# Sliding-window attention inside a two-layer decoder step: ScalarE's order within a step, two weight splits moved to VectorE, and a three-block start of one output projection

**Profiler page.** One profiled execution on the slowest core, in us unless ns is written; L12 is line 12 of the kernel. 1 busy time (PEld: TensorE's weight loads), 2 busy tenths in 40 slices (PEclk: granted clock), 3 DMA queues, 4 the chain that ended last, 5 costly groups with the idle time before them and its releaser, 6 DMA issues.

```text
span 1919.5 us, 27509 instructions
## 1 busy us (share of the span) xinstructions
PE 1872.1 (98%) x10554; PEld 1711.2 (89%) x10554; DVE 1114.0 (58%) x1946; ACT 894.3 (47%) x1771; POOL 543.5 (28%) x547
## 2 busy tenths in 40 slices
PE   7989999999999999999999999999999999999997
PEld 5768887788989998899999989999998999999897
DVE  7975757657783427357743554693346469342734
ACT  6764435545573225346632344573225347432632
POOL 0121225733122123431211252122125222212531
PEclk9999999999999999999999999999999999999999
DMA  6667885377675764566767546776763676676365
GB/s 237 234 255 256 300 315 196 136 285 279 252 275 209 262 243 168 181 226 253 274 235 277 195 149 249 266 277 228 283 221 118 241 281 248 254 272 245 127 213 182
DMA packets 110481, 451.00 MB, mean 235 GB/s; under 512 B 14836, under 2 KB 55060, under 8 KB 66324
## 3 DMA queue, kind: packets, MB, share of 16 engines
q1 hardware_dynamic: 110352, 449.25, 65.0%
HBM read 362.69 MB, written 86.52 MB: 234 GB/s over the span
## 4 chain that ended last, share of the span: by engine, by line
PE 73%; DVE 13%; ACT 8%; DMA 3%; issue 2%; POOL 1%; SPq 0%; DVEq 0%; ACTq 0%
PE psum L1415 67%; ACT scores L875 2%; PE psum L1515 2%; DVE conv_out L1088 2%; DMA w_stage<-w_big 2%; PE psum L1483 2%; DVE gate_tanh L1140 1%; PE psum L1454 1%; DVE lru_or_o L1121 1%; PE psum L1497 1%; DVE resid L1157 1%; DVE gate_i L1105 1%; DVE inv_rms L1054 1%; PE psum L1427 1%; DMA w_split<-w_cache 1%
## 5 line engine op out<-in xcount | busy, mean ns | idle before, releaser
L1415 PE MATMUL psum<-b_hi,w_split 128*128 128x384 f32 (+2 forms) x2880 | 798.9, 352 | 6.2 <-POOL b_lo L676 3.4
L1415 PE MATMUL psum<-a_hi,w_split 128*128 128x384 f32 (+2 forms) x2560 | 722.4, 356 | 9.4 <-DVE a_lo L1048 6.9
L1415 PEld LDWEIGHTS psum<-b_hi,w_split 128*128 128x128 f32 x2880 | 529.8, 188 | 36.9 <-POOL b_lo L676 5.0
L1415 PEld LDWEIGHTS psum<-a_hi,w_split 128*128 128x128 f32 x2560 | 471.7, 188 | 43.4 <-issue 9.3
L1415 PE MATMUL psum<-b_lo,w_split 128*128 128x384 f32 (+2 forms) x1440 | 502.2, 349 | 0.0
L1415 PE MATMUL psum<-a_lo,w_split 128*128 128x384 f32 (+2 forms) x1280 | 446.7, 349 | 0.0
L655 POOL TENSOR_TENSOR square_sum<-square_sum,square 128x384 f32<-128x384 f32 (+2 forms) x139 | 154.2, 1109 | 541.9 <-ACT square L811 541.9
L1415 PEld LDWEIGHTS psum<-b_lo,w_split 128*128 128x128 f32 x1440 | 270.9, 188 | 11.8 <-issue 0.4
L1415 PEld LDWEIGHTS psum<-a_lo,w_split 128*128 128x128 f32 x1280 | 241.0, 188 | 18.2 <-issue 4.6
L811 ACT ACTIVATE square<-resid 128x384 f32<-128x384 f32 (+2 forms) x140 | 77.4, 553 | 265.2 <-DVE resid L1326 180.9
L665 POOL TENSOR_TENSOR gate_tanh<-gate_tanh,lru_or_o 128x384 f32<-128x384 f32 (+1 forms) x80 | 88.6, 1112 | 327.4 <-DVE gate_tanh L1140 326.9
(11 more groups left out here) (176 smaller groups left out, 2341.6 us busy)
## 6 DMA issues: line engine op xcount, KB each, us to landing
w_split<-w_cache SPq DMA_DIRECT2D x272, 1024.0 KB, 4.9
w_cache<-w_split SPq DMA_DIRECT2D x68, 1024.0 KB, 6.6
w_stage<-w_big SPq DMA_DIRECT2D x68, 512.0 KB, 5.5
w_split<-w_cache_small SPq DMA_DIRECT2D x64, 256.0 KB, 4.4
x_stage<-x SPq DMA_DIRECT2D x32, 192.0 KB, 5.5
resid<-x SPq DMA_DIRECT2D x4, 1536.0 KB, 10.5
y_out<-resid SPq DMA_DIRECT2D x3, 1536.0 KB, 10.3
w_cache_small<-w_split SPq DMA_DIRECT2D x16, 256.0 KB, 6.5
```

What stands on the lines that cost most here:

```text
L1415: ins = nc.tensor.matmul(bank(g, c), W[:, s, w, k, :], x[:, k, 0:tt], start=(k == 0 and n == 0), stop=(k == nk - 1 and n == 2))
```

**Timings so far.**

- median of 3 runs: 1922.39 us (1922.23 to 1924.47)
- the profiled execution: time, span: 1921.33 us, 1919.5 us
- TensorE matmuls (PE) busy: 1872.1 us, 98% of the span
- VectorE (DVE) / ScalarE (ACT) / GpSimd (POOL) busy: 1114.0 / 894.3 / 543.5 us
- mean granted TensorE clock: 0.995
- DMA, mean rate over the span: 235 GB/s

**Task.**

```python
def _sink_attention(q, k, v, dist, valid, sinks, slopes):
    s = jnp.einsum('...qkgd,...skd->...kgqs', q.astype(jnp.float32), k.astype(jnp.float32)) * (HEAD_DIM ** -0.5)
    s = s - slopes[:, :, None, None] * dist.astype(jnp.float32)
    s = jnp.where(valid, s, NEG_INF)
    sink_col = jnp.broadcast_to(sinks.astype(jnp.float32)[:, :, None, None], s.shape[:-1] + (1,))
    p = jax.nn.softmax(jnp.concatenate([s, sink_col], axis=-1), axis=-1)[..., :-1]
    return jnp.einsum('...kgqs,...skd->...qkgd', p, v.astype(jnp.float32))

def _mixer_b(u, kbuf, vbuf, w_in, sinks, w_out):
    proj = u @ w_in                      # 1024 -> q, k, v, gate
    ...
    return (o * jax.nn.silu(gate)) @ w_out, new_k, new_v
```

**Modification.** ScalarE's two copies of a step's turn are issued before the first unit's exponentials of the next step, instead of after them; the copy of the attention output stays between the two units' exponentials. In chunk 0 the low parts of the output blocks 1 and 2 are made by VectorE at the ends of attention steps 6 and 7, instead of by GpSimd. In chunk 1 (the one with samples) the output projection begins with three interleaved blocks instead of two.

```diff
+O_WIDE = 3
...
-GPSIMD_LOWS = range(G1 + AHEAD, O1 + AHEAD)
+GPSIMD_LOWS = range(G1 + AHEAD, G1 + AHEAD + 6)
...
# ScalarE, attention
                     after = steps[i + 1] if i + 1 < n else None
+                    if i < n:
+                        turned(g, i, steps[i])
                     if after == "samples":
                         exps(g, SAMPLE_EVENT, 0, SSC, SKEYS)
                     elif after is not None:
                         unit_exps(g, 2 * after)
-                    if i < n:
-                        turned(g, i, steps[i])
-                        if i and steps[i - 1] != "samples":
-                            o_tiles(g, steps[i - 1])
+                    if 0 < i < n and steps[i - 1] != "samples":
+                        o_tiles(g, steps[i - 1])
                     if after is not None and after != "samples":
                         unit_exps(g, 2 * after + 1)
...
# VectorE, attention
+                    if g == 0 and i < KT and G1 + i + AHEAD not in GPSIMD_LOWS:
+                        split_low(G1 + i + AHEAD)
...
# TensorE, output projection
                         a, b, o = (Bhi, Blo, "y0") if kind == "O" else (Ahi, Alo, "y1")
+                        wide = O_WIDE if kind == "o" and seqs_of(g) else 2
                         if m == 0:
                             for k0, k1 in ((0, KT - 2), (KT - 2, KT)):
                                 project(g, c, a, b, lo[o], k0, k1)
-                                project(g, c + 1, a, b, None, k0, k1)
-                        if m > 1:
+                                for n in range(1, wide):
+                                    project(g, c + n, a, b, None, k0, k1)
+                        if m >= wide:
                             project(g, c, a, b, None)
```

**Predicted.** The prediction took TensorE to bound the kernel, its matmuls busy 1872.1 of 1919.5 us, so only its waits could be won. Terms of 5 + 1 + 1.8 = 7.8 us gave 1914.6 us, range 1910.5 to 1919.5 us.

**After the run.** The edit saved 0.59% of the run time.

The changed kernel takes 1911.65 us (median of 6 runs, 1910.56 to 1915.49) against 1923.59 us for the kernel before on the same chip (6 runs): a ratio of 0.9941, 95% interval 0.9928 to 0.9954, that is 8.8 to 13.8 us faster. The profiled execution has a span of 1912.1 us at a granted clock of 0.994 (before: 1919.5 us at 0.995); at 1913.88 us it is one of the longer ones of its six.

What follows compares the result with a forecast made beforehand.

Steps and rivals of the forecast that it cites:

- Chunks 2 to 4, 5 us predicted: End of attention in chunks 2 to 4: TensorE's waits for GpSimd's masked probabilities, 5.5 us in all, would give 5 us.
- the account: End of chunk 2: copies of about 1.0 us fit ScalarE's 1.33 us idle; GpSimd starts 1.4 to 1.8 us earlier.
- Chunk 0, 1 us predicted: End of chunk 0: same pattern as chunks 2 to 4, an idle piece of 1.44 us in the chain, 1 us gained.
- The splits, taken as even: Chunk 0: two splits leave GpSimd (2.39 us each), cost VectorE 1.30 each; second unit's exponentials end about 1 us sooner.
- Chunk 1, 1.8 us predicted for the third block: Chunk 1's output projection: 18 matmuls, 3.4 us, go ahead of the last two k tiles, against a 2.2 us wait.
- The way to be slower: Copies first delay exponentials some 0.3 us in about 30 steps, near 1930 us; chance of slower by over 0.2%: 0.07.

**Why the prediction was right, and which of its terms were mis-sized.**

The main cause is ScalarE's order. With that order alone (the two copies of a step's turn, its transposed probabilities, ahead of the next exponentials, nothing else changed) the kernel took 1911.39 us, a ratio of 0.994 (0.9927 to 0.9952); with the whole change 1911.65 us, 0.9941 (0.9928 to 0.9954); with the other two parts alone 1921.77 us, 0.999 (0.9981 to 0.9999). The predicted 1914.6 us (7.8 us faster) had the direction and the mechanism, and the range of 1910.5 to 1919.5 us holds the result. Its sum is under the measured 8.8 to 13.8 us, and the main reason is one term, that of chunk 0.

**Chunks 2 to 4, 5 us predicted: right.** TensorE's values waited 1.8 us in each for GpSimd's masked probabilities, because ScalarE made 1.35 us of exponentials before the copy that GpSimd masks. With the order alone, as with the whole change, the three waits (5.5 us) are gone and each chunk's attention stage (from the first weight load of the values to that of the next mean square) is 1.8 to 2.0 us shorter (85.8 to 84.0 us in chunk 2).

**Why that wait stood there: the account was half of it.** The prediction argued from one step, where 1.33 us of ScalarE's idle time hold both copies. That suffices: with the new order at the last step alone (the last one with exponentials) the kernel took 1915.09 us and the three waits fell below what the profile lists. The exponentials came no later for it, as predicted: in chunk 2 the last ones start 27.13 us after those of three steps earlier (1090.12 to 1117.25 us), as in the kernel before (1093.01 to 1120.14 us). But with the new order at every step except that one, which by the prediction's account should have left the waits, it took 1915.23 us and they shrank to 0.7 us each. In the trace before, exponentials in chunk 2 came 8.87, 9.14 and 9.12 us apart, TensorE's scores 8.7 to 8.8 us. The copies between two sets of exponentials made the loop of ScalarE and VectorE longer than TensorE's step, and the lag (4.9 to 5.8 us from scores to exponentials) met TensorE at the last step, which is 1.64 us shorter than the others for want of scores. After the change ScalarE waits for TensorE instead of VectorE: its idle time for row maxima went from 94.6 to 18.1 us, that for the turn from 14.0 to 91.3 us.

**Chunk 0, 1 us predicted: the mis-sized term.** The prediction counted one idle piece of 1.44 us at the end of chunk 0 and took VectorE's read of the gate as a wait that stays. The order alone shortened this chunk's attention stage from 122.2 to 118.0 us, 4.2 us, and took away all its 3.7 us of waits, which the list of TensorE's waits before gives for 290 to 400 us:

```profile
PE psum L1515 <- issue: 2.7, 2, 1.4
PE psum L1415 <- DVE gate_half L1130: 1.0, 2, 0.5
```

The first line is two pieces, 1.26 us before the values that start at 371.16 us and 1.44 us before those at 381.85. Each ends 0.1 us after GpSimd's masks (371.06 and 381.75 us), though the list names no releaser. The gate's read was late because VectorE fell behind TensorE: before, its product for the gate (line 1140) started 10.76 to 10.85 us apart in six steps from 317.84 to 371.90 us; with the order alone 10.06 us apart, from 318.72 to 369.02; TensorE's own step there is 10.06 us (1.62 + 1.93 + 1.02 + 5.49). These 0.7 us a step were not counted.

Two things shorten VectorE's step in chunk 0. The copies, about 1.0 us, no longer stand between two sets of exponentials that it waits for. And the product itself took 2.04 to 2.36 us in those six steps before, beside a weight split of GpSimd, but 0.81 to 1.30 us in the first five with the order alone (1.80 in the sixth), because GpSimd is through with its masks, and so starts the split, earlier. By these rows either would do (an estimate: 10.8 us less 1.0, or less 1.0 to 1.5, is under 10.06); no run separates the two. Nor does the lag alone set chunk 0's waits: with the order at the last step alone the products still came 10.8 us apart up to there, yet the stage took 119.1 us, 3.1 us less than before; with the order at all steps but that one it took 118.9.

**The splits, taken as even: right when alone, a loss beside the new order.** With the splits on VectorE but ScalarE's old order, chunk 0 took 122.2 us, as before. With both, it took 119.0 us instead of 118.0, and one wait of 1.0 us came back at its end. So chunk 0 gained 3.2 us net (4.2 less 1.0) where the prediction had 1. The timeline of VectorE with the whole change shows how (start us, us, engine, line, what):

```profile
368.30 1.22 DVE L1063 TENSOR_TENSOR w_split<-w_stage,w_split 128x1024 fp32r<-128x1024 f32 x1
369.44 0.69 DVE L1141 SCALAR_TENSOR_TENSOR gate_tanh<-gate_tanh,gate_half 128x512 f32<-128x512 f32 x1
370.04 0.69 DVE L1131 SCALAR_TENSOR_TENSOR gate_half<-psum,inv_rms 128x512 f32<-128x512 f32 x1
370.64 1.92 DVE L1063 TENSOR_TENSOR w_split<-w_stage,w_split 128x1024 fp32r<-128x1024 f32 x1
```

And that of GpSimd beside it ([idle before <- releaser]):

```profile
370.20 1.27 POOL L666 TENSOR_TENSOR gate_tanh<-gate_tanh,lru_or_o 128x512 f32<-128x512 f32 x1 [2.94 <-DVE gate_tanh L1141]
371.44 3.53 POOL L677 TENSOR_TENSOR a_lo<-gate_tanh,a_hi 128x512 fp32r<-128x512 f32 x2
374.93 2.97 POOL L691 TENSOR_TENSOR probs_t<-probs_t,from_before_t 128x512 f32<-128x512 f32 x2
```

VectorE makes the split ahead of the gate's product, so GpSimd, which needs that product, sits idle for 2.94 us, some 1.2 of them for the split; then the second split runs beside GpSimd's low parts, and the pair takes 3.53 us (2.55 with the order alone); that split takes 1.92 us where the first took 1.22 (the prediction had 1.30 for each). The mask ends at 377.90 us, and TensorE, which was ready at 377.04, starts the values at 378.00. With the order alone GpSimd made the split in that idle time, and the mask ended at 377.63 us, just before TensorE wanted it at 377.76.

The splits were not simply moved from one engine to another, for the two slow each other: the gate's product on VectorE takes 0.69 us with GpSimd idle (369.44 us above) and took 2.32 us in the kernel before, from 361.14 to 363.46, while GpSimd made a split from 360.54 to 362.91 us. The Trainium skill, page "SBUF — State Buffer", section "Who interferes with whom", says that a VectorE instruction with two SBUF inputs contends with a GpSimd instruction that reads SBUF. This product and these splits have such inputs, and the trace agrees, with 0.69 against 2.32 us.

**Chunk 1, 1.8 us predicted for the third block: right.** With the order alone TensorE waits 2.3 us there for the last low parts of the output projection's input, with three blocks 0.5 us, with either order. With ScalarE's old order the two other parts together gain 1.8 us (0.2 to 3.7), and chunk 0 has none of it. Beside the new order it can't be told apart in the total: 1911.65 us with all parts and 1911.39 with the order alone, where the waits say 1.8 us gained and 1.0 lost.

**The way to be slower did not come.** Copies that stand first do wait for the turn (91.3 us of ScalarE's idle time in all), but the exponentials don't come later for it: in chunk 2 with the whole change they follow the copies directly and start 8.7 to 8.8 us apart (1089.38, 1098.13, 1106.93 and 1115.64 us), as TensorE's steps do.

**What the waits add up to.** The attention stages list 12.0 us of waits before (3.7, 2.8, and 5.5 in chunks 2 to 4) and 1.5 us after: 10.5 us, inside the measured 8.8 to 13.8. The profiled executions differ by only 7.4 us in span, since the one after has 2.6 us of waits for weight loads (0.9 before) and a stretch at half clock that the one before has not.

**What to carry to other kernels.**

When several engines go round a loop beside the one that bounds the kernel, compare the period of each engine's loop with the bounding engine's own step: here a loop that was some 0.4 us longer showed no wait for several steps, and its lag showed where the bounding engine's step became shorter, at the end of a stage. In an engine's in-order queue, put first the instruction whose inputs are ready first and whose output another engine needs for a long job (here a copy of 0.6 us that GpSimd works on for 1.3 us), if the engine is idle there anyway. Moving work between VectorE and GpSimd is worth a look at who waits for the instruction behind it: here the split cost VectorE 1.2 us ahead of a product that GpSimd was already waiting for, and a second one ran beside GpSimd's own work and stretched it from 2.55 to 3.53 us.

**What the runs showed of the hardware that was not expected.**

In three of the six profiled executions the granted clock of TensorE fell, for a stretch in chunk 1 beside the sample tokens' values, to near its lower level (1.2 of 2.4 GHz), without any wait of TensorE. The windows view of the whole change (us, busy us and instructions of PE, PEld, DVE, ACT and POOL, granted clock, DMA share, GB/s) gives a mean of 0.58 over 4.1 us:

```profile
735.30:739.40 4.10, 4.10 (x16) 3.92 (x15) 2.57 (x7) 0.00 (x0) 0.00 (x0) 0.58 0.02 6
```

The same twelve projection matmuls in the chain of waits of the kernel before:

```profile
738.52 2.46 PE psum L1415 x12
```

and of the whole change, with the matmuls of the samples' values ahead of them:

```profile
732.80 1.90 PE psum L1562 x16
734.70 0.64 PE psum L1565 x4
735.34 4.02 PE psum L1418 x12
```

They took 4.02 us instead of 2.46, so the stretch costs about 1.6 us. Ahead of it TensorE ran small matmuls (32 columns and a 32-row set) for 2.5 us, and was busy throughout; but the kernel before has the same sixteen 32-column matmuls there, in 1.90 us, and kept its clock. The stretch is not the change's: the kernel with ScalarE's old order and the other two parts has it (0.58 from 738 to 742 us), and so has the one with the new order at all steps but the last (the twelve matmuls in 4.02 us); the kernels with the new order alone and with it at the last step only have not (2.46 us). What decides it is open.
